# Halving the last feed-forward pair by tokens, moving a bias column, and reordering sums in a two-layer trunk

**Profiler page.** The page is one execution under the profiler, slowest core; times in us unless marked ns, Lnnn a source line. Parts: engine busy times, 40 slices in busy tenths (PEclk is TensorE's granted clock), DMA queues, the critical chain, the costliest instruction groups (busy, mean ns, idle before and its releaser), DMA issues.

```text
span 2788.6 us, 43311 instructions
## 1 busy us (share of the span) xinstructions
PE 2543.3 (91%) x16293; PEld 2351.7 (84%) x16293; DVE 1644.6 (59%) x2433; ACT 784.7 (28%) x1146; POOL 1227.9 (44%) x825
## 2 busy tenths in 40 slices
PE   8995867899898899999999979789899999999994
PEld 8995535566598899999999968788899999999983
DVE  5999665666426755555555567743865555545545
ACT  3022442333404332222222222220532222222213
POOL 4445330000021566666666663222366666666651
PEclk9998987999999999999999989899999999999997
DMA  4117620000210111111111121100011111111101
GB/s 160 62 46 190 206 88 1 1 1 1 87 38 16 43 46 45 49 45 45 45 45 45 49 54 34 46 31 31 16 46 45 45 49 45 49 53 45 48 27 64
DMA packets 105982, 145.11 MB, mean 52 GB/s; under 512 B 28766, under 2 KB 69214, under 8 KB 105822
## 3 DMA queue, kind: packets, MB, share of 16 engines
q1 hardware_dynamic: 85934, 124.97, 14.1%
q10 hardware_dynamic: 16880, 11.54, 1.4%
q0 software_dynamic: 3072, 7.35, 1.0%
HBM read 134.88 MB, written 13.07 MB: 53 GB/s over the span
## 4 chain that ended last, share of the span: by engine, by line
PE 73%; DVE 19%; issue 3%; ACT 2%; DMA 1%; POOL 1%; SPq 1%; DVEq 0%; POOLq 0%; ACTq 0%; PEldq 0%
PE PS L1219 31%; PE PS L833 11%; DVE CA L1984 7%; PE PS L1317 6%; PE PS L1322 6%; PE PS L1321 6%; PE PS L1179 4%; PE PS L1165 1%; PE PS L1149 1%; PE PS L1169 1%; PE PS L1237 1%; DVE BM L2277 1%; DMA VWS<-swv 1%; PE PS L905 1%; DVE Y L2377 1%
## 5 line engine op out<-in xcount | busy, mean ns | idle before, releaser
L749 POOL TENSOR_TENSOR SLL<-RAWQ,SLH 128x512 fp32r<-128x512 f32 x296 | 495.7, 1681 | 457.2 <-ACT SLH L1696 457.2
L1696 ACT ACTIVATE SLH<-RAWQ 128x512 fp32r<-128x512 f32 x296 | 186.4, 631 | 891.3 <-PE PS L1219 456.4
L2488 DVE TENSOR_TENSOR Y<-Y,PS 128x364 f32<-128x364 f32 (+1 forms) x480 | 254.9, 531 | 222.1 <-PE PS L1322 220.9
L695 POOL CAST WH<-RAW 128x1024 fp32r<-128x1024 f32 x42 | 58.4, 1390 | 711.1 <-DMA RAW<-wst 368.8
L1317 PE MATMUL PS<-HH,SLH 128*128 128x364 f32 (+1 forms) x960 | 318.4, 332 | 9.3 <-DVE Y L2486 8.9
L1322 PE MATMUL PS<-HH,SLL 128*128 128x364 f32 (+1 forms) x960 | 315.3, 328 | 0.0
L1321 PE MATMUL PS<-HL,SLH 128*128 128x364 f32 (+1 forms) x960 | 315.0, 328 | 0.0
L833 PE MATMUL PS<-XH,WH 128*128 128x364 f32 (+2 forms) x1032 | 233.3, 335 | 48.5 <-DVE XL L1945 13.6
L833 PE MATMUL PS<-XL,WH 128*128 128x364 f32 (+2 forms) x1032 | 232.1, 334 | 0.0
L833 PE MATMUL PS<-XH,WL 128*128 128x364 f32 (+2 forms) x1032 | 230.4, 332 | 0.0
L833 PEld LDWEIGHTS PS<-XH,WH 128*128 128x128 f32 x1032 | 182.4, 193 | 50.9 <-issue 27.8
(11 more groups left out here) (427 smaller groups left out, 5988.2 us busy)
## 6 DMA issues: line engine op xcount, KB each, us to landing
RAWQ<-wst SPq DMA_DIRECT2D x264, 256.0 KB, 2.6
RAW<-wst SPq DMA_DIRECT2D x42, 512.0 KB, 3.5
XRAW<-xT SPq DMA_DIRECT2D x8, 546.0 KB, 9.8
Y<-xT SPq DMA_DIRECT2D x8, 546.0 KB, 7.1
yT<-Y ACTq DMA_DIRECT2D x3, 1456.0 KB, 9.7
KVP<-cache POOLq DMA_DIRECT2D x32, 128.0 KB, 4.7
KVP<-cache SPq DMA_DIRECT2D x32, 128.0 KB, 4.4
win_old<-win_past SPq DMA_DIRECT2D x1, 4032.0 KB, 18.0
```

What stands on the lines that cost most here:

```text
L749: pool.tensor_tensor(lo[:, :], raw[:, :], hi[:, :].bitcast(F32), ALU.subtract).then_inc(op_ready, 1)
L1696: act.activation(dst[:, :], src[:, :], ACT.Copy).then_inc(op_hi, 1)
L2488: ins = dve.tensor_tensor(y, y, acc, ALU.add)
```

**Old kernel.**

| what | value |
|---|---|
| time, median of 3 | 2789.57 us (2789.3 to 2792.74) |
| profiled execution | 2790.62 us, span 2788.6 us |
| PE busy | 2543.3 us (91%) |
| DVE busy | 1644.6 us (59%) |
| POOL busy | 1227.9 us (44%) |
| ACT busy | 784.7 us (28%) |
| PE's part of the chain that ended last | 73% |
| granted clock, 2703.2 to 2710.0 us, after PE's idle time at the end of layer 1's pairs | 0.55 |
| granted clock, 2710.0 to 2734.0 us | 1.00 |
| DVE busy, 1642.0 to 1669.3 us (norm behind layer 0) | 24.20 us of 27.30 |

**Computes.**

```python
def _swiglu(x, w1, w3, w2):
    return (jax.nn.silu(x @ w1) * (x @ w3)) @ w2

for l in range(DEPTH):                      # DEPTH = 2, D_FF = 2816
    h = mixer(x)                            # attention + convolution, or pooling
    x = _layer_norm(ALPHA * x + h, p['ln1_g'][l], p['ln1_b'][l])
    x = _layer_norm(ALPHA * x + _swiglu(x, p['w1'][l], p['w3'][l], p['w2'][l]), p['ln2_g'][l], p['ln2_b'][l])
```

**Modification.**

- In the last pair of each layer, silu, gating, high part and low part run once for each token half. The first half goes ahead of DVE's last two subtractions and multiplications of the pair. `last_second` waits for the second half only from its second chunk on.
- The bias column (with the padding) moves from the end of the second half to the end of the first: the first half now holds 542 tokens and 4 other columns, the second 546 tokens. Instructions that spanned both halves (silu, gating, scaling of rows) become two.
- The additions of `T1` move ahead of those of `T4`, and so ahead of the second reciprocal. ACT's high parts of `T1`, `T2` and `T4` now stand together ahead of its copy out of PSUM.
- POOL adds up the rows of chunk 0 ahead of the first split of the next projection's weights, chunk 1 ahead of the second split, chunk 2 ahead of the third. TensorE starts on the next projection's first chunk before it takes the last `wide_mean` of layer 0.
- `X4H` and `X4L` get other places.

```diff
@@ pool
             ffn_operands(0)
+            row_sums(0, [0])
             split_one(AT_INC)
-            row_sums(0)
+            row_sums(0, [1])
             split_one(AT_INC + 1)
+            row_sums(0, [2])
             split_one(AT_INC + 2)
@@ tensor: two_tiles
+                    if c == 0:
+                        wide_mean(L, 2)
@@ tensor: last_second
                     for q in range(2):
-                        pe.wait_ge(hl_done[q], FG + layer * FG)
+                        pe.wait_ge(hl_done[q], FG + layer * (FG, LAST_Q)[q])
                     for c in range(NCH):
+                        if c == 1:
+                            pe.wait_ge(hl_done[1], LAST_Q + layer * LAST_Q)
...
                 last_second()
-                norm_rest(2 * layer + 2)
+                if layer == 1:
+                    last_rest(4)
@@ scalar
-                high_sum("T3", 5, 1)
+                high_sum("T3", 4, 1)
                 root(0)
...
                 root(1)
+                high_sum("T1", 14, 2)
                 high_sum("T2", 9, 2)
-                copy_half(A1[:, HALVES[1]], 4, 7)
+                high_sum("T4", 19)
+                copy_half(A1[:, HALVES[1]], 4, 8)
...
                 copy_first(f0 + 9, 0, h0 + 1)
-                high_sum("T1", 17, 2)
                 pair_high(4, 4, o0 + 6, loads_of(0, 1), s0)
-                high_sum("T4", 17)
...
-                round_of(FG - 1, last_high)
-                silu(1, h0 + FG, e0 + EVAC_ALL)
-                last_high(3)
-                hidden_high(1, h0 + FG)
+                def first_half(x):
+                    if x == PAIR + W2U + 4:
+                        silu(1, h1 + FG, e0 + EVAC_ALL - 6, 0)
+                    if x == PAIR + W2U + 5:
+                        half_high(h1 + FG, 0)
+                    if x == PAIR + W2U + 6:
+                        last_high(3)
+
+                round_of(FG - 1, last_high, first_half)
+                silu(1, h1 + LAST_Q, e0 + EVAC_ALL, 1)
+                half_high(h1 + LAST_Q, 1)
@@ vector
                 half_over(0)
+                sum_rows("T1", 0, B12F, ALU.subtract, 4)
                 sum_rows("T4", 1, XOF["T2"], ALU.subtract, 9)
                 half_over(1)
-                low_sum("T2", 25, 13)
+                low_sum("T2", 25, 19)
...
                 gated_hidden(0, h0 + 1, e0 + 2)
-                sum_rows("T1", 0, B12F, ALU.subtract, 13)
-                low_sum("T1", 26, 17)
+                low_sum("T1", 24, 14)
                 second_sum(e0 + 2, c0 + 5, f0 + 9)
-                low_sum("T4", 27, 17)
+                low_sum("T4", 26, 19)
...
-                gated_hidden(1, h0 + FG, e0 + EVAC_ALL)
-                hidden_low(1, h0 + FG)
+                def first_half():
+                    half_gated(h1 + FG, e0 + EVAC_ALL - 2, 0)
+                    half_low(h1 + FG, 0)
+
+                round_of(FG - 1, False, first_half)
+                half_gated(h1 + LAST_Q, e0 + EVAC_ALL, 1)
+                half_low(h1 + LAST_Q, 1)
```

More of the change, by code:

```diff
@@ L99 @@
 T_ORDER = ("T3", "T2", "T1", "T4")
-XHI_ALL, XLO_ALL, XSUM_ALL = 27, 22, 17
+XLO_ALL, XSUM_ALL = 22, 19
 SUM_ALL = SUMS * (N_PAIR - 1)
@@ L103 @@
 HALVES = (slice(0, TH), slice(TH, TP))
+TB = T - TH
+ROWS = (slice(0, TB), slice(TB, T))
+WIDE = (TB, TH)
+LAST_Q = FG + 1
+XHI_ALL = 26
 LNB = (0, 3, 5, 8, 10)
@@ L293, in build @@
            for (t, h), (name, n) in {(0, 0): ("T2", 0), (0, 1): ("T3", 0), (1, 0): ("T1", 0), (1, 1): ("T2", 0)}.items()}
-    X4H = place("X4H", [P, Q4], F32R, X_AT["T1"][1])
-    X4L = place("X4L", [P, Q4], F32R, X_AT["T1"][1] + size(Q4))
+    X4H = place("X4H", [P, Q4], F32R, r_sum + size(Q4) + size(TH))
+    X4L = place("X4L", [P, Q4], F32R, f_piece(7) + size(TH))
+    assert size(TH) + size(Q4) <= size(TP) and size(TH) >= 4 * TH
     W2H = [place(f"W2H{i}", [P, Q4], F32R, X_AT["B11"][0] + i * size(Q4)) for i in range(W2U)]
@@ L730, in split_one, with row_sums @@
                 pool.tensor_tensor(WL[:, s, :], RAW[:, s, :], WH[:, s, :].bitcast(F32), ALU.subtract).then_inc(w_split, 1)
-            def row_sums(layer):
+            def row_sums(layer, chunks):
                 before = 1 + 12 * (FG * (layer + 1) - 1)
-                for c in range(NCH):
+                for c in chunks:
                     at = slice(c * CH, (c + 1) * CH)
@@ L782, in ffn_operands @@
                 low_part(SLL[2], RAWQ[1], SLH[2], r0 + 3)
+                pool.wait_ge(ln_mean, LNB[2 * layer + 1] + 2)
                 low_part(X4L, RAWQ[3], X4H, r0 + 4)
@@ L800, in _ @@
             ffn_operands(1)
-            row_sums(1)
+            row_sums(1, range(NCH))
         @block.tensor
@@ L891, in row_means @@
                 for t, b in ((0, 6), (1, 4)):
-                    for out, at in half_chunks(b):
-                        mm = pe.matmul(out, ones_d, YS[:, t * TH + at.start:t * TH + at.stop], start=True, stop=True)
+                    for out, at in half_chunks(b, WIDE[t]):
+                        mm = pe.matmul(out, ones_d, YS[:, t * TB + at.start:t * TB + at.stop], start=True, stop=True)
                         if used[0]:
@@ L942, in wide_var, with last_rest @@
                 var(SQ, ones_d, KT, LSQ[L], c)
-            def norm_rest(L):
+            def last_rest(L):
                 wide_mean(L, 2)
-                if L == 4:
-                    wide_var(L, 1)
-                    wide_var(L, 2)
+                wide_var(L, 1)
+                wide_var(L, 2)
             project("in", AT_IN, N_IN)
@@ L1233, in half_var @@
                         pe.wait_ge(ln_sqrt, LNB[L] + 1)
-                    for out, at in half_chunks(6):
+                    for out, at in half_chunks(6, WIDE[t]):
                         for h in range(2):
@@ L1326, in second @@
                     for q in range(2):
-                        pe.wait_ge(hl_done[q], it + layer * FG)
+                        pe.wait_ge(hl_done[q], it + layer * (FG, LAST_Q)[q])
                     for j in range(W2U):
@@ L1692, in ffn @@
                 r0, f0, c0, e0 = READY_ALL * layer, FULL_ALL * layer, COPY_ALL * layer, EVAC_ALL * layer
-                o0, s0, x0, h0 = FREE_ALL * layer, SUM_ALL * layer, XSUM_ALL * layer, FG * layer
+                o0, s0, x0, h0, h1 = FREE_ALL * layer, SUM_ALL * layer, XSUM_ALL * layer, FG * layer, LAST_Q * layer
                 def high_part(dst, src):
@@ L1699, in high_rows @@
                     act.wait_ge(wn_cent, CENTRES[L] + 2 * t + h + 1)
-                    n = TH if t == 0 else T - TH
+                    n = WIDE[t]
+                    if t == 0:
+                        act.activation(XOH[name][:, :, n:TH], Y[:, K4 * h:K4 * h + K4, T:TP], ACT.Copy).then_inc(xo_hi, 1)
                     for k in range(K4):
-                        act.activation(XOH[name][:, k, 0:n], Y[:, K4 * h + k, t * TH:t * TH + n], ACT.Identity,
+                        act.activation(XOH[name][:, k, 0:n], Y[:, K4 * h + k, ROWS[t]], ACT.Identity,
                                        scale=PR[:, gain + K4 * h + k:gain + K4 * h + k + 1]).then_inc(xo_hi, 1)
-                    if t:
-                        act.activation(XOH[name][:, :, n:TH], Y[:, K4 * h:K4 * h + K4, T:TP], ACT.Copy).then_inc(xo_hi, 1)
                 def square(h, t):
@@ L1709, in square @@
                         act.wait_ge(ln_var, LNB[L] + 1)
-                    act.activation(SQH[t, h][:, :, :], Y[:, K4 * h:K4 * h + K4, HALVES[t]], ACT.Square).then_inc(ln_sq, 1)
+                    act.activation(SQH[t, h][:, :, 0:WIDE[t]], Y[:, K4 * h:K4 * h + K4, ROWS[t]], ACT.Square).then_inc(ln_sq, 1)
                 def whole_rows():
-                    n = T - TH
                     for k in range(K4):
-                        act.activation(B12F[:, k, 0:n], Y[:, k, TH:T], ACT.Identity,
+                        act.activation(B12F[:, k, :], Y[:, k, ROWS[1]], ACT.Identity,
                                        scale=PR[:, gain + k:gain + k + 1]).then_inc(xo_hi, 1)
-                    act.activation(B12F[:, :, n:TH], Y[:, 0:K4, T:TP], ACT.Copy).then_inc(xo_hi, 1)
                 def copy_half(dst, b, products):
@@ L1729, in whole_row @@
                     act.wait_ge(wn_scaled, SCALED[L] + m + 1)
-                    act.activation(Y[:, m, :], Y[:, m, :], ACT.Identity, bias=PR[:, gain + KT + m:gain + KT + m + 1]).then_inc(wn_y, 1)
+                    act.activation(Y[:, m, 0:T], Y[:, m, 0:T], ACT.Identity, bias=PR[:, gain + KT + m:gain + KT + m + 1]).then_inc(wn_y, 1)
                 def high_sum(name, sums, products=0):
@@ L1782, in last_high, with silu @@
                     high_part(W2H[j], RAWQ[q])
-                def silu(q, n, evac_at):
+                def silu(q, n, evac_at, half=None):
                     act.wait_ge(evac, evac_at)
-                    act.activation(A1[:, 0:T], A1[:, 0:T], ACT.Silu, bias=A1[:, T:T + 1]).then_inc(silu_done[q], 1)
```

(86 more changed lines are left out.)

20 lines of the change are left out of this document (10 added, 10 removed).

**Outcome.** The edit saved 0.78% of the run time.

The changed kernel takes 2769.1 us (median of 4 runs, 2765.8 to 2772.0), against 2790.4 us for the kernel before on the same chip (2789.3 to 2792.7): ratio 0.9922, 95% interval 0.9905 to 0.9939, about 21 us. The profiled execution was the fastest of the four, with a span of 2763.9 us; so the traces differ by 24.7 us where the medians differ by 21.3.

A forecast was written before the change was run, and what follows sets the result against it. The prediction took the pairs as bound by TensorE, with gains where it waits for others: 5 + 5 + 6 + 3 = 19 us, so 2789.6 - 19 = 2770.6 us; it predicted 2770 us, range 2762 to 2779 us.

The forecast's parts named there:

- Step 1: End of each layer's pairs: halves save 3.5 us of TensorE waiting and 1.5 us of slow clock, 5 us per layer.
- Step 2: Norm behind layer 0: 7 us of TensorE's 6.2 and 2.3 us waits saved, 1 us lost to late norm: 6 us.
- Step 3: First pair of each layer: T1's 2.87 us of additions move to DVE's variance wait; 1.5 us saved per layer.
- Step 4: Halved silu, gating and scaling: the extra instructions cost some 0.1 us each, off TensorE's path.
- The slower outcome that was named: Evacuation chain of every pair: stretched so TensorE waits 0.6 us more in 44 pairs, 26 us; kernel about 2797 us.

**Why the forecast time was right and its terms were not.**

The forecast was 2770 us (19 us saved, from four terms); the kernel takes 2769.1 us, 21 us less than before. That the sum is right is luck: the two largest errors, some 12 us too little for the first pairs and a loss of 8 us that was not forecast at all, have opposite signs, and so have the two smaller ones, at the ends of the layers.

The stages meant here are, for each layer, the first pair (from the last addition ahead of the feed-forward block to the second pair's first results), the first round (from there to the third pair's first results), the other rounds (to the last pair's), and the end (what is left of the last pair, the last w2 products and the norm behind them).

**The main cause.** TensorE no longer stands where it waited for DVE, ACT and POOL around the feed-forward blocks. The largest single step lies behind layer 0's block: end and norm there went from 96.8 to 83.0 us. With POOL's old order (all row additions in one go, behind the first weight split) and the last mean ahead of the next projection put back, that stage took 94.2 us and the kernel 2782.75 us; 11.2 us hang on these two, about half on each (88.8 us with only the mean put back, one run). Second are the first pairs, 7.4 and 7.6 us shorter; with T1's additions put back behind the gating, and ACT's high parts and copy at their old turns, they took 4.1 and 4.4 us more, and the kernel 2777.3 us. Third are the halves of the last pair: with one chain over all tokens the kernel took 2777.7 us, 3.8 us more at layer 0's end and 4.2 at layer 1's. Against these stands a loss in the first round of each layer, 4.9 and 3.0 us.

**Step 1, the halves (forecast: 5 us in each layer, 3.5 of waiting and 1.5 of slow clock).** The mechanism was right: TensorE started 0.9 us behind the last product (0.7 forecast), filled two PSUM banks and stood again, 3.17 us in layer 1 and 3.50 in layer 0, because DVE empties banks only behind the second half. The waiting was sized too high. A wait of 6.71 us became two of 0.90 and 3.17 us in layer 1, 2.6 us less, and 2.3 us less in layer 0; the forecast's own parts (6.7 less 0.7 less some 3) make 3.0 and not 3.5 us. The share of the clock came out in layer 1. Before, 6.8 us ran at a granted clock of 0.55; after the change, behind the shorter wait, 4 us ran at 0.58, so mostly still at the lower of TensorE's two levels (1.2 GHz of 2.4). Clock time lost is 3.1 us before and 1.7 after, 1.4 less. In layer 0 it was less: 7 us at 0.66 before (1626 to 1633 us) and 4 us at 0.57 after (1624 to 1628 us), 0.7 us less. Undoing the halves cost 3.8 and 4.2 us, 8.0 in all where 10 were forecast.

**Step 2, the norm behind layer 0 (forecast: 6 us).** The two waits, 6.2 us for POOL's sums and 2.3 us for the weight split, were the right ones, and they went to 0.3 us and to nothing. I kept 1 us back for a late norm of the second chunk and left out the slow clock behind these waits. Undone, the step was worth 11.2 us, more than the 8.5 us of waits. In the kernel before, the mean behind the last sums waited 3.3 us, its two matmuls took 1.58 us where they take 0.77 in the changed kernel, and the granted clock from 1660 to 1700 us was 0.87 against 1.00. With only the mean put back ahead of the projection, the same wait (3.28 us) and the same 1.58 us came back. From 1618 to 1700 us the mean granted clock was 0.88 before and 0.98 after the change.

**Step 3, the first pair (forecast: 1.5 us in each layer).** This is the term that was sized worst: 7.4 and 7.6 us were measured. I had taken the 2.87 us of T1's additions and gone no further. The price is the wait that ended behind them: TensorE stood 4.11 us for a weight's low part. ACT works in order, waited for T1's sum, and could not make that weight's high part, from which POOL makes the low part. With the additions early, ACT's grouped high parts did delay the copy out of PSUM (the wait for it grew from 0.7 to 2.0 us), as forecast, and the 4.11 us went. Another piece was not in the forecast at all: a new wait keeps POOL's additions from running beside most of DVE's low rows of B11, which took 4.94 us before and 2.87 us in the changed kernel. Put into the kernel before by itself, this wait shortened the first pairs by 2.2 and 1.4 us in the traces; the times (0.9991, interval 0.9982 to 1.0001) fit with that without proving it. Some 1 to 2 us of each first pair's gain stay open. The bias column's new place may be the source, but no run moved it alone, and the same code's first pairs came out up to 2 us apart (86.0 to 88.0 us in layer 1).

**Step 4, the extra instructions (forecast: 0.1 us each, off TensorE's path).** This failed in size and in place. In the first round DVE scales eight rows of Y between emptying banks, and TensorE waits for it there (7.6 us against 4.2 before in layer 0, 7.6 against 4.6 in layer 1), so the halved scaling counts. The rows show why it costs more than 0.12 us a pair: one instruction of 1,092 columns took 1.35 us, two halves took 1.47 us alone and 2.5 us beside POOL, one pair 3.6 us. In the kernel before, a POOL instruction that started during the scaling was the one that got longer (2.30 us); with halves it got in between (1.74 us) and the second half waited (1.82 us). Whole instructions waited too where POOL had started first, but only four of 16 (2.0 to 2.4 us), while ten of 16 pairs did. Halving only this scaling in the kernel before made the first rounds 5.0 and 3.8 us longer and the kernel 6 us slower (1.0024, interval 1.0013 to 1.0035). The Trainium skill, page "SBUF — State Buffer", section "Who interferes with whom", says that a DVE instruction with two inputs in SBUF contends with a GpSimd instruction that reads SBUF, that what they share is an exclusive lock, and that the order of issue decides which one waits. The trace agrees: 1.35 and 2.30 us with DVE first, 2.39 us for DVE with POOL first, 2.52 and 1.74 us with the halves.

**The slower outcome that was named**, 0.6 us more in every pair, did not come: the other rounds took 601.4 and 601.3 us before, 601.2 and 601.4 us after, although silu and gating are halved there as well. There TensorE doesn't wait for DVE: neither trace has a wait of PE in these rounds.

In sum the forecast had 10, 6 and 3 us of gain and no loss. Measured by stages it was 8.0 us for the halves (undone), about 10 for the rest of layer 0's end, 15.0 for the first pairs, and a loss of 7.9 us in the first rounds. The steps measured one by one (11.2, 8.5, 8.0 and 3.6 us, less 8.8) come to 22.5 of the 24.7 us between the two traces.

**What to carry to other kernels.**

When an addition moves ahead on one engine, price it by the wait that ends last behind it, not by its own length: here 2.87 us of DVE held ACT, which held POOL, which held TensorE for 4.11 us. Splitting an instruction of DVE also opens a gap for POOL; before halving one that works from SBUF beside a busy POOL, look whether TensorE waits for it, and halve only where it does not (in the other rounds the halved gating cost nothing) or where the earlier start pays. Read the slow clock behind each wait of TensorE at that wait itself and add it to the wait's price: behind the waits of layer 0's end it was missing from the forecast, and waits of 2.56 and 3.33 us at the same place, in two kernels, were followed by a granted clock of 0.50 and of 1.00.

**What the runs showed of the hardware.**

- Two DVE halves beside a POOL instruction took 2.5 us where one whole instruction that had started first took 1.35 us (2.39 us where POOL had started first); alone they took 1.47 us.
- A wait of TensorE of 3.17 us, between stretches at a granted clock of 1.00, was followed by 4 us at 0.58, and the 6.71 us wait of the kernel before by 6.8 us at 0.55: halving the wait did not spare the slow stretch, it shortened it.
- A wait of 3.33 us, with POOL's old order put back, was followed by 20 us at 1.00, one of 2.56 us in the kernel before by 3 us at 0.50. The length of a wait alone doesn't tell here what the clock will do behind it.
